# Attention masks one recurrent pair earlier, and gated-linear norms as token rows

**Profile.** How to read it: one execution, slowest core, us unless ns; L and a number is a source line. 1 busy time by engine, 2 the same in 40 slices (tenths; PEclk the granted TensorE clock), 3 DMA queues, 4 the chain that set the end, 5 groups by cost and what they waited for, 6 DMA issues and landing times. The chain is left out here.

```text
span 1597.8 us, 22506 instructions
## 1 busy us (share of the span) xinstructions
PE 1575.3 (99%) x7630; PEld 1276.4 (80%) x7630; DVE 702.4 (44%) x1351; ACT 683.7 (43%) x1108; POOL 799.8 (50%) x1060
## 2 busy tenths in 40 slices
PE   7999999999999999999999999999999999999997
PEld 6677776777888888888888888778988888888886
DVE  5496886664233212121232445653333651552454
ACT  6436886554334423232243434653643442342342
POOL 6344754333455454545445542256644555556553
PEclk9999999999999999999999999999999999999998
DMA  5222222113233232223233321133323233233231
GB/s 194 98 93 77 82 79 80 54 53 119 93 105 92 92 106 92 95 93 101 92 108 99 110 89 43 51 118 106 114 89 102 80 105 105 79 105 105 79 105 66
DMA packets 45109, 149.80 MB, mean 94 GB/s; under 512 B 4648, under 2 KB 7856, under 8 KB 45040
## 3 DMA queue, kind: packets, MB, share of 16 engines
q1 hardware_dynamic: 38592, 139.48, 27.2%
q10 hardware_dynamic: 6448, 9.38, 1.7%
HBM read 146.59 MB, written 2.11 MB: 93 GB/s over the span
## 5 line engine op out<-in xcount | busy, mean ns | idle before, releaser
L302 POOL TENSOR_TENSOR w_lo<-w_raw,w_hi 128x256 fp32r<-128x256 f32 x1056 | 799.6, 789 | 773.6 <-ACT w_hi L940 773.0
L940 ACT ACTIVATE w_hi<-w_raw 128x1024 fp32r<-128x1024 f32 x264 | 274.8, 1051 | 311.1 <-PE job L336 303.0
L334 PE MATMUL job<-a_hi,w_hi 128*128 128x512 f32 (+1 forms) x992 | 385.9, 389 | 8.6 <-POOL w_lo L302 8.6
L336 PE MATMUL job<-a_hi,w_lo 128*128 128x512 f32 (+1 forms) x992 | 380.2, 383 | 0.0
L335 PE MATMUL job<-a_lo,w_hi 128*128 128x512 f32 (+1 forms) x992 | 380.1, 383 | 0.0
L334 PE MATMUL job<-b_hi,w_hi 128*128 128x512 f32 x952 | 375.1, 394 | 0.8 <-DVE sq L1498 0.5
L336 PE MATMUL job<-b_hi,w_lo 128*128 128x512 f32 x952 | 370.9, 390 | 0.0
L335 PE MATMUL job<-b_lo,w_hi 128*128 128x512 f32 x952 | 370.5, 389 | 0.0
L334 PEld LDWEIGHTS job<-a_hi,w_hi 128*128 128x128 f32 x992 | 186.9, 188 | 61.8 <-issue 12.3
L336 PEld LDWEIGHTS job<-a_hi,w_lo 128*128 128x128 f32 x992 | 186.9, 188 | 37.0
L335 PEld LDWEIGHTS job<-a_lo,w_hi 128*128 128x128 f32 x992 | 187.1, 189 | 34.8
(11 more groups left out here) (309 smaller groups left out, 1444.6 us busy)
## 6 DMA issues: line engine op xcount, KB each, us to landing
w_raw<-w_all SPq DMA_DIRECT2D x264, 512.0 KB, 3.5
arena<-x_t ACTq DMA_DIRECT2D x8, 512.0 KB, 5.8
arena<-rg_w ACTq DMA_DIRECT2D x1, 1024.0 KB, 7.3
arena<-mem_t ACTq DMA_DIRECT2D x1, 1024.0 KB, 6.8
out_t<-arena SPq DMA_DIRECT2D x4, 256.0 KB, 2.0
out_t<-arena ACTq DMA_DIRECT2D x4, 256.0 KB, 2.0
spare<-row_table ACTq DMA_DIRECT2D x3, 256.0 KB, 4.8
arena<-consts ACTq DMA_DIRECT2D x1, 384.0 KB, 4.0
```

The costliest lines, as they stand in the source:

```text
L302: nc.gpsimd.tensor_tensor(w_lo[:, sl, c], raw[:, sl, c], w_hi[:, sl, c].bitcast(F32), ALU.subtract).then_inc(s("lo_ready"), 1)
L334: mm(ps[:, 0:n], w_hi[:, sl, c], hi[:, kt, 0:n], start=kt == 0, stop=False)
L336: ins = mm(ps[:, 0:n], w_lo[:, sl, c], hi[:, kt, 0:n], start=False, stop=kt == last)
L940: fn(w_hi[:, sl], raw[:, sl], ACT.Copy).then_inc(s("hi_ready"), 1)
```

**Timings so far.**

| what | value |
|---|---|
| median of 3 runs | 1599.94 us (1599.83 to 1600.06) |
| the profiled execution: its time, its span | 1599.64 us, 1597.8 us |
| granted TensorE clock, mean share of full | 0.996 |
| TensorE (PE) busy | 1575.3 us, 99% of the span |
| VectorE (DVE) busy | 702.4 us, 44% |
| ScalarE (ACT) busy | 683.7 us, 43% |
| GpSimd (POOL) busy | 799.8 us, 50% |

**Task.**

```python
score = jnp.where(visible, score, -jnp.inf)          # first layer, per chunk of 64 queries
_, idx = lax.top_k(score, top_k)
s = jnp.where(valid[:, :, None, None, :], s, -jnp.inf)

o = (o_intra + o_inter).transpose(0, 2, 3, 1, 4).reshape(B, T, GLA_HEADS, GLA_DV)
o = o * lax.rsqrt(jnp.mean(o * o, axis=-1, keepdims=True) + EPS) * gla_gain
o = o.reshape(B, T, GLA_VW) * jax.nn.silu(r)

m = jnp.maximum(jnp.max(s, axis=-1, keepdims=True), sink)
p = jnp.exp(s - m)
p = p / (jnp.sum(p, axis=-1, keepdims=True) + jnp.exp(sink - m))
h = h + jnp.concatenate([o_gla, o_swa], axis=-1) @ w_out
```

**Change tried.** The sums of squares of the four gated-linear heads become four matmuls of 32 equal columns each, which leave each head's sums as rows of tokens on 32 partitions of one bank. The root and the inverse are taken over the whole bank, 128 by 512, and each head's inverse is spread to all partitions by one matmul of one row. The first two spreads run ahead of the window attention's first scores, the other two behind the seventh row tile of the last input job, and ScalarE loads the root's table ahead. The copies of the first heads, the halves of the first output job, and ScalarE's first copies of transposed weights are reordered: the first one of the second head goes ahead of the next exponentials. The masks of the first layer's attention are built in the third recurrent pair, not in the fourth.

```diff
-        go_sums = t_ps[0][:, 0:P].rearrange("p (t c) -> p t c", c=32)
+        go_inv_rows = sq[:, 0, :]
...
             def go_spread(h):
...
-                spread(t_ps[(h + 1) % 2], 4 + h).then_inc(s("go_spread"), 1)
+                row = slice(32 * h, 32 * h + 1)
+                mm(t_ps[(h + 1) % 2][:], ones2[row, 0:1].to_broadcast([1, P]), go_inv_rows[row],
+                   start=True, stop=True).then_inc(s("go_spread"), 1)
...
             for h in range(4):
-                if h == 2:
-                    open_job(J_IN2 + 18)
-                    block_of(J_IN2 + 18, range(2), b_hi, b_lo)
-                for t in range(QT):
-                    ins = mm(go_sums[:, t, 2 * h:2 * h + 2], go_sqr[h][:, t * P:t * P + P], ones2,
-                             start=True, stop=True)
+                ins = mm(t_ps[0][32 * h:32 * h + 32, :], ones2[:, 0:1].to_broadcast([P, 32]), go_sqr[h],
+                         start=True, stop=True)
             ins.then_inc(s("go_sum"), 1)
+            open_job(J_IN2 + 18)
+            block_of(J_IN2 + 18, range(0, 6), b_hi, b_lo)
+            pe.wait_ge(s("go_inv"), 1)
+            for h in range(2):
+                go_spread(h)
...
             swa_scores(0)
-            block_of(J_IN2 + 18, range(2, KT), b_hi, b_lo).then_inc(s("job_done"), 1)
-            pe.wait_ge(s("go_inv"), 1)
-            for h in range(4):
+            block_of(J_IN2 + 18, range(6, 7), b_hi, b_lo)
+            for h in range(2, 4):
                 go_spread(h)
+            block_of(J_IN2 + 18, range(7, KT), b_hi, b_lo).then_inc(s("job_done"), 1)
...
                 half_job(t, 0, (0, 1))
-                if t >= 1:
+                if t == 0:
+                    open_half(t, 1)
+                    half_job(t, 1, (0, 1))
+                else:
                     swa_values(t - 1)
...
                 swa_turn(t, 0, 1)
-                open_half(t, 1)
-                half_job(t, 1, (0, 1))
+                if t >= 1:
+                    open_half(t, 1)
+                    half_job(t, 1, (0, 1))
...
+            fn(small[:, 72:73], eps, ACT.Sqrt).then_inc(s("act_step"), 1)
+            act.wait_ge(s("go_sum"), 1)
+            fn(go_inv_rows, t_ps[0][:], ACT.Sqrt, scale=1.0 / P, bias=eps).then_inc(s("go_root"), 1)
             split(J_IN2 + 21)
-            act.wait_ge(s("go_sum"), 1)
-            fn(rcol[:, :, 4:8], go_sums[:, :, 0:8:2], ACT.Sqrt, scale=1.0 / P, bias=eps).then_inc(s("go_root"), 1)
...
-            def take_turn(t, half):
-                for c in range(2):
+            def take_turn(t, half, cs=(0, 1)):
+                for c in cs:
...
+            y2_high(0)
+            y2_high(1)
             swa_exp(0, 0)
+            y2_high(2)
+            y2_high(3)
             swa_exp(0, 1)
-            for f in range(4):
-                y2_high(f)
             for t in range(4):
                 split(J_OUT2 + 3 + t)
                 if t >= 1:
                     y2_high(3 + t)
-                for half in range(2):
-                    take_turn(t, half)
-                    if t < 3:
-                        swa_exp(t + 1, half)
+                take_turn(t, 0)
+                if t == 0:
+                    take_turn(t, 1, (0,))
+                if t < 3:
+                    swa_exp(t + 1, 0)
+                take_turn(t, 1, (1,) if t == 0 else (0, 1))
+                if t < 3:
+                    swa_exp(t + 1, 1)
...
-                if i == 3:
+                if i == 2:
                     settle()
                     did(v.memset(keep[:, 0, 0:64], 0.0))
...
-            v.reciprocal(rcol[:, :, 4:8], rcol[:, :, 4:8]).then_inc(s("go_inv"), 1)
+            v.reciprocal(go_inv_rows, go_inv_rows).then_inc(s("go_inv"), 1)
...
+            go_norm(0)
+            go_norm(1)
             swa_max(0, 0)
+            y2_low(0)
+            y2_low(1)
+            go_norm(2)
+            go_norm(3)
+            take_in2(18)
             swa_max(0, 1)
             swa_inverse(0, 0)
-            go_norm(0)
-            go_norm(1)
-            y2_low(0)
-            go_norm(2)
-            y2_low(1)
-            go_norm(3)
             y2_low(2)
             y2_low(3)
-            take_in2(18)
```

**Effect.** Run time stayed within half a per cent, down by 0.18%.

| | before | after |
|---|---|---|
| median | 1599.89 us (20 runs, 1598.51 to 1600.46) | 1596.51 us (20 runs, 1595.89 to 1597.95) |
| ratio, 95% interval | | 0.9982 (0.9976 to 0.9988) |
| profiled execution: time, span | 1599.64, 1597.8 us | 1596.53, 1594.7 us |
| TensorE busy | 1575.3 us | 1571.1 us |

The kernel is faster by 0.18% over all runs, an interval of 0.12 to 0.24%: clear of noise, and on neither side of 0.2% for certain. The medians alone are 0.21% apart, because the times of each kernel lie in two groups: before, 13 near 1600.1 us and 7 near 1598.7; after, 3 near 1597.9 and 17 near 1596.5. Group against group the gain is some 2.3 us.

The account below looks back on a forecast made before the run. TensorE, busy for 99% of the span, was taken to bound the kernel. Sums (2.4 us) and spreads (1.4) less a copy wait (0.7) net some 3 us, plus 0.8 from the masks: 1595.9 us, range 1594.0 to 1598.6.

Parts of the forecast that it names:

- The sums would save 2.4 us: Gated-linear norms' sums on TensorE: four side-by-side 32-column matmuls take about 1.1 us instead of about 3.5, saving 2.4 us.
- The spreads would save 1.4 us if the row groups overlap: Spreads of the norms' inverses: two pairs of one-row matmuls take 2.2 us, not 3.6; one after another they save nothing.
- The forecast's case for slower: Spreads don't overlap, long inverse and first exponentials each hold TensorE 2 to 3 us: 1602 us; slower had chance 0.05.
- The long inverse would end about when the job's six row tiles do: VectorE's 512-column inverse, estimated 3.2 us, ends about with the last input job's six row tiles (4.1 us); TensorE waits tenths.
- One copy would end last for 0.7 us, net some 3 us: Between both heads' first turns, with the weights' second half opened earlier, the copy ends last, estimated 0.7 us; net some 3.
- The masks would give back 0.8 us: First attention pair: masks a pair earlier free 2.7 us of VectorE; the 0.60 us ScalarE wait and shorter waits may return 0.8.
- the gain of over 0.2% that was held likeliest: Whole kernel: faster by over 0.2% had chance 0.63, within 0.2% 0.32, slower 0.05.

**Why the prediction was right in its direction and where it missed.**

**The main cause.** The kernel is faster by 0.18% (interval 0.12 to 0.24%; medians 1599.89 and 1596.51 us) because the small matmuls of the gated-linear norms now run side by side on TensorE, which is busy for 99% of the span. That is 2.45 of the 2.74 us that the traces give to the change; the earlier masks give the other 0.29. From the job ahead of the norms to the first values of the window attention TensorE's line shrank from 31.47 to 29.02 us, part by part, from start to start:

| part of that line | before | after | difference |
|---|---|---|---|
| sums of squares | 3.48 us | 0.99 us | -2.49 |
| spreads | 3.64 | 2.10 | -1.54 |
| last input job, now cut in three | 5.70 | 6.01 | +0.31 |
| the first output tile's products | 6.77 | 6.17 | -0.60 |
| its four turns | 1.28 | 3.09 | +1.81 |
| scores, the job ahead and the rest | 10.60 | 10.66 | +0.06 |

The waits between the first output tile's products and turns are counted to one or the other. With both spreads of a pair in one row group (all heads read one head's row), and everything else as in the change, a pair took 1.91 us in place of 1.05 and the kernel 1598.04 us. With the sums one after another as well, of 128 columns each, it took 1602.28 us, beside 1599.27 of before; of its profiled execution (1603.97 us) an estimated 3.4 us come from TensorE's clock, which fell twice there. One after another, the new matmuls take some 3.3 + 2 x 1.91 = 7.1 us, as long as the 7.12 of the old ones; side by side they take 3.09. That they are fewer is worth next to nothing here, that they run side by side the whole 4.0. The Trainium skill says the same in "TensorE: Matmul & The Clock Gate", in the section "Why this matters for your kernels": operands that start at different multiples of 32 partitions fall into separate row groups, outputs that do into separate column groups, and such matmuls run concurrently. The traces agree, with 0.99 us for four sums against some 3.3 and 1.05 us for two spreads against 1.91.

**The sums would save 2.4 us: right.** They saved 2.49. The query norms had the same shape, and their record gave the size.

**The spreads would save 1.4 us if the row groups overlap: right.** They do, and it was 1.54. The forecast's case for slower (no overlap, and two waits of 2 to 3 us) did not come.

**The long inverse would end about when the job's six row tiles do: right.** Scaled from two short ones it was put at 3.2 us; it took 3.35, ended at 981.92 us, and TensorE went on at 982.02.

**One copy would end last for 0.7 us, net some 3 us: the wait was right, the net too high.** That wait came, with 0.78 us for ScalarE. Two more were not in the sum: 0.25 us ahead of the tile's second half, whose bank VectorE empties of the last input job at 989.12 us, and 0.55 us ahead of the second tile, whose bank it empties at 998.42, behind one head's inverse and the next one's maxima. The last input job, cut in three, took 0.31 us longer. A wait of 0.43 us of before went. The net was 2.45 us.

**Moving the second half of the first output tile ahead was worth nothing by itself, and cost nothing.** With it put back where it was, and the rest of the change kept, the kernel took 1596.27 us and the line 29.07 us: TensorE then waits 1.67 us ahead of the second scores for the other head's maxima. VectorE and ScalarE set the pace of this step either way.

**The masks would give back 0.8 us: this step failed.** It was 0.29 by the traces of before and after, and 0.26 with the masks alone put back. The forecast took the 0.60 us that TensorE's turns wait for ScalarE there as a result of VectorE's work; it stayed at 0.58. VectorE's timeline after, in the last recurrent pair, shows where its 2.7 us went:

```profile
222.72 1.30 DVE L1509 SCALAR_TENSOR_TENSOR arena<-arena 128x512 f32<-128x512 f32 x2 [1.76 <-ACT arena L1111]
...
227.92 1.30 DVE L1509 SCALAR_TENSOR_TENSOR arena<-arena 128x512 f32<-128x512 f32 x2 [0.94 <-ACT arena L1111]
...
230.82 0.92 DVE L1512 TENSOR_TENSOR arena<-arena 128x512 f32<-128x512 f32 x1 [1.61 <-ACT arena L1115]
```

VectorE is free earlier and then waits for ScalarE, whose gates, table loads and exponentials set the pace there. Only the wait of 0.28 us in which VectorE itself came last went.

**The total.** 4.0 us were forecast (the steps add up to 2.4 + 1.4 - 0.7 + 0.8 = 3.9), and the traces give 2.45 + 0.29 = 2.74 to the change. The medians differ by 3.4 (by 1.9 to 3.8 within the interval). So the gain of over 0.2% that was held likeliest is not certain: over all runs it is 0.18%. That the medians come this near to the forecast is in part luck: between the two profiled executions 1.05 us comes from the end of the kernel, where the last spread ran at half clock before and at full clock after. It ran at half clock again in an execution with most of the change in it, so half clock there is not bound to the old kernel; whether the change makes it rarer, the runs don't settle.

**The order is what keeps the gain.** With the new matmuls in the old order the kernel took 1600.44 us beside 1599.11 of before (ratio 1.0006, 0.9997 to 1.0016). The long inverse stood ahead of both heads' maxima, the norms came behind them, TensorE waited 1.82 us for the first norm, and then ran at about half clock for some 3 us; that the wait made the clock fall is not shown. Of the parts of the new order, the runs show one (the place of the first output tile's second half) to be worth nothing by itself; the others, the early norms and the early copies, were not tried apart.

**What to carry to other kernels.**

Where TensorE is the bottleneck, price small matmuls by whether they can run side by side, and not by their number: here four sums of 32 columns each took 0.99 us together, and two spreads of rows at different multiples of 32 partitions 1.05. A shorter chain on TensorE can need its neighbours reordered in the same step: in the old order a wait of 1.82 us, and a lower clock behind it that cost some 1.5 more, took the gain away. Freed time on a helper engine is worth only those waits in which that engine came last: read the releaser of each wait before adding it to the sum.

**What the runs showed of the hardware that was not expected.**

With the new matmuls in the old order, TensorE did two spreads of one row, waited 1.82 us and did two more; then the granted clock of the next 4 us was 0.56 and 0.59, after which it was 1.00 again. With nothing side by side it fell twice, to 0.56 and 0.66 over 3 and 5 us, each time within 1.5 us behind a pair of one-row spreads of 1.91 us, and with TensorE busy throughout (3.00 of 3.00 and 5.00 of 5.00 us). Such pairs alone do not do it: with the sums side by side and the spreads in one row group, the same two pairs of 1.91 us left the clock at 1.00 from 982 to 1002 us. With the second half of the first output tile put back, a wait of 1.67 us left it at 1.00 too. What makes the difference these runs don't settle.
